# The inverse's Z by transposing T on TensorE and a copy on ScalarE, in place of a third product

## The chip, the cores and the metric

The kernel runs on the 8 cores of one Trainium2 chip. Each core computes 64 of the 512 rows of the output, with no exchange between cores. A core has TensorE (PE, products), VectorE (DVE), ScalarE (ACT), GpSimd (POOL), and a queue (SP) from which transfers start. The metric is device time in microseconds of the slowest core, as the median of several runs.

## The reference, cut to what matters

One encoder layer: a bidirectional gated DeltaNet with 8 heads, a windowed attention, an output projection, a cross-attention into a memory, a gated feed-forward block and a norm. The change lies in the DeltaNet. For each head, direction and chunk of 64 positions it needs the inverse of a unit triangular matrix:

```python
m = jnp.where(tril_strict, jnp.einsum('bhncd,bhnsd->bhncs', k_beta, k) * decay, 0.0)
t_mat = lax.linalg.triangular_solve(eye + m, jnp.broadcast_to(eye, m.shape),
                                    left_side=True, lower=True, unit_diagonal=True)
u = jnp.einsum('bhncs,bhnsd->bhncd', t_mat, v_beta)
```

then the states are carried from chunk to chunk (the scan). Everything is float32.

## The kernel before, in words

A core runs 9 passes, `i` = 0 to 8: one for each head, and a ninth for the core's own rows in the backward direction. A pass handles four 128x128 matrices at once (`TILES` = 4, two chunks on the diagonal of each), so one tile of 128x512 holds all four and one PSUM bank takes their four products.

The inverse goes by doubling. `A` holds the off-diagonal matrices. `Z` starts (slot 12, event `tt`) as the inverse of the 2x2 blocks, `T` as its transpose, made by four transposes on TensorE (line 634) and a copy on ScalarE (line 810). Then come levels `e` = 1 to 5 (`LEVELS` = 6), and in each:

- event `y`: TensorE multiplies A by T (line 642, bank 4); VectorE masks the result to the blocks of this level and writes `Yt` (line 979);
- event `xt`: TensorE makes the product that updates T (line 648, bank 5; not in level 5), then the one that updates Z (line 649, bank 6). VectorE subtracts the first from T (line 983) and the second from Z (line 985).

T and Z are each other's transposes throughout. The inverse that the scan uses is Z after level 5.

The order of the work is written out by hand. `events(i)` gives one list of events for the pass, in 24 slots, and each engine walks the same list and does its part of each event, in order. Within a slot stand: one scan event of the head before (`r`, `u` or `sn`, lines 653, 661, 667 on TensorE), `raw` where there is one (VectorE takes finished projections out of PSUM), the stage of this head (`HEAD_STAGES`), and the fills. A fill (`dn`, lines 509 to 539) is a piece of the next head's input projection: about a dozen products with 272 columns or fewer. Heads 0 to 6 have fills: two or three in each of slots 0 to 12, and one in each of slots 13, 15, 17, 19 and 21. Level `e` has `y` in slot 11 + 2e and `xt` in slot 12 + 2e. In head 7 the fills are replaced by one tile of the z or q projection in each slot (lines 501, 502), and in the ninth pass by key and value projections (lines 509 to 512 and 714 to 716) in slots 9 to 23.

Every weight tile comes by transfer into a ring, is rounded by ScalarE to a high half (`w_hi`, line 484), and VectorE (for some tiles GpSimd) computes the low half (`w_lo`, line 491). Both are called through `ahead(n)`, two tiles before TensorE uses the tile, at the fill event that first belongs to a new tile. One such call falls into slot 15 of heads 0 to 6.

The scan of the head before needs, in turn, `r` on TensorE, `zb` on VectorE (line 989), `u` on TensorE, `nb` on ScalarE (line 814), `sn` on TensorE, and the state updates on VectorE (lines 1003, 1013).

Of the kernel before, what the change touches and what calls it, by code (L numbers as in the profile page):

```python
# [21 lines left out]
ACT = mybir.ActivationFunctionType  # L22
# [7 lines left out]
T = 512  # L30
# [170 lines left out]
               8: [("sq", 0)], 9: [("kn", 0)], 10: [("tr", 0)], 11: [("kq", 0)], 12: [("tt", 0)]}  # L201
HEAD_STAGES.update({11 + 2 * lv: [("y", lv)] for lv in range(1, LEVELS)})
HEAD_STAGES.update({12 + 2 * lv: [("xt", lv)] for lv in range(1, LEVELS)})


FILL_SLOTS = [s for s in range(13) for _ in range(3 if s == 9 else 2)] + [11 + 2 * lv for lv in range(1, LEVELS)]
# [135 lines left out]
def build(nc, a, out):  # L342
# [3 lines left out]
    def S(name):  # L346
        if name not in sem_of:
            sem_of[name] = ctx.enter_context(nc.semaphore(name))
        return sem_of[name]
# [166 lines left out]
    def tensor_dn(pe):  # L516
# [45 lines left out]
        for i in range(H + 1):  # L562
# [4 lines left out]
            def four(bank, f):  # L567
                for c in range(TILES):
                    ins = f(ps[bank][:, c * P:(c + 1) * P], c)
                return ins  # L570

            for kind, e in events(i):
# [70 lines left out]
                elif kind == "xt":  # L643
# [2 lines left out]
                        pe.wait_ge(S("zev"), 5 * i + e - 1)  # L646
                    if e < LEVELS - 1:
                        four(5, lambda o, c: pe.matmul(o, Z[:, c, :], B["Yt"][:, c, :], start=True, stop=True)).then_inc(S("t"), 1)  # L648
                    four(6, lambda o, c: pe.matmul(o, B["Yt"][:, c, :], Z[:, c, :], start=True, stop=True)).then_inc(S("x"), 1)  # L649
                elif kind == "r":  # L650
                    pe.wait_ge(S("s"), 7 * h + e)
                    t = e // 2
# [67 lines left out]
    def scalar_dn(act, ahead):  # L720
# [17 lines left out]
        for i in range(H + 1):  # L738
            par = i % 2
            flat = lambda t: t.rearrange("p c n -> p (c n)")  # L740
            for kind, e in events(i):
# [11 lines left out]
                elif kind == "gsum":  # L753
                    act.wait_ge(*once("gsum_mm"))
                    c0 = GT * 32
                    for dst, n in ((B["eg"], GT), (B["er"], TILES), (B["el"], CORES)):
                        ins = act.activation(dst[:, :, :].rearrange("p t h -> p (t h)"), ps[6][:, c0:c0 + n * H], ACT.Exp)
                        c0 += n * H
                    ins.then_inc(S("gexp"), 1)
                elif kind == "decay":  # L760
                    act.wait_ge(S("decay"), i + 1)
                    if i > 0:
                        act.wait_ge(S("es"), i)
                        act.wait_ge(S("at"), i)
                    act.activation(flat(B["E"][:, :, :]), ps[4][:, :], ACT.Exp).then_inc(S("decays"), 1)
                elif kind == "ev":
                    act.wait_ge(S("raw"), 2 * e + 2)
                    if e >= 2:
                        act.wait_ge(S("r"), 7 * (e - 1))
                    if e >= 1:  # L770
                        act.wait_ge(S("trv"), e)
                        act.wait_ge(S("own"), 2 * e)
                    w = lambda j: prm[:, A_CONV + 2 * 3 * H + j * H + e:A_CONV + 2 * 3 * H + j * H + e + 1]
                    mid = slice(HALO, HALO + OWN)
                    blocks = lambda t: t.rearrange("p (b n) -> p b n", b=CORES)
                    act.activation(blocks(B["kT"][:, e % 2, :]), B["raw_k"][:, :, mid], ACT.Copy, scale=w(1))
                    act.activation(blocks(B["vT"][:, :]), B["raw_v"][:, :, mid], ACT.Copy, scale=w(2))
                    act.activation(B["qown"][:, e, :], B["raw_q"][:, mid], ACT.Copy, scale=w(0)).then_inc(S("ctap"), 1)
                elif kind == "silu":
                    act.wait_ge(S("conv"), i + 1)  # L780
                    act.activation(B["kT"][:, par, :], B["kT"][:, par, :], ACT.Silu)
                    act.activation(B["qown"][:, i, :], B["qown"][:, i, :], ACT.Silu)
                    after(act_own, act, act.activation(B["vT"][:, :], B["vT"][:, :], ACT.Silu))
                    act.activation(B["sqb"][:, 0:T], B["kT"][:, par, :], ACT.Square)
                    act.activation(B["sqb"][:, T:T + OWN], B["qown"][:, i, :], ACT.Square).then_inc(S("sqr"), 1)
                    nc.scalar.preload_act_table_set(LN_EXP)
                elif kind == "sq":
                    act.wait_ge(S("sq"), i + 1)
                    if i > 0:
                        act.wait_ge(S("kn"), i)  # L790
                    act.activation(B["rn"][:, 0:T], ps[5][:, :], ACT.Ln, bias=eps[:, 0:1])
                    after(act_own, act, act.activation(B["rn"][:, T:T + OWN], ps[6][:, 0:OWN], ACT.Ln, bias=eps[:, 0:1]))
                    act.activation(B["rn"][:, :], B["rn"][:, :], ACT.Exp, scale=-0.5).then_inc(S("rn"), 1)
                    if i < H - 1:
                        nc.scalar.preload_act_table(ACT.Silu)
                elif kind == "tr":
                    if i >= 2:
                        act.wait_ge(S("u"), 8 * (i - 1))
                    if i < H:
                        act.wait_ge(S("trk"), i + 1)  # L800
                        for t in range(TILES):
                            ins = act.activation(B["kd"][:, par, t, :], ps[4][:, t * P:(t + 1) * P], ACT.Copy,
                                                 scale=B["er"][:, t, i:i + 1])
                        ins.then_inc(S("kd"), 1)
                    act.wait_ge(S("trv"), i + 1)
                    act.activation(flat(B["vt"][:, par]), ps[5][:, :], ACT.Copy).then_inc(S("vt"), 1)
                elif kind == "tt":
                    act.wait_ge(S("tt"), i + 1)
                    act.wait_ge(S("y"), 5 * i)
                    act.activation(flat(B["T"][:, :, :]), ps[5][:, :], ACT.Copy).then_inc(S("t0"), 1)  # L810
                elif kind == "u":
                    act.wait_ge(S("u"), 8 * h + e + 1)
                    dst = B["nb"][:, e % 2, :] if e < 7 else B["newf"][:, h, :]
                    act.activation(dst, ps[7][:, P:2 * P], ACT.Copy, scale=B["beta"][:, e // 2, h:h + 1]).then_inc(S("new"), 1)  # L814
                elif kind == "xs":
                    for k in (2 * e, 2 * e + 1):
                        act.wait_ge(S(f"xs_in{k // 8}"), 16)
                        act.activation(XS["xs"][:, k, 0, :], XS["xs_raw"][:, k, :], ACT.Copy, scale=gain(G_MIX, k))\
                            .then_inc(S("xs_hi"), 1)
                elif kind == "z":  # L820
                    ahead(N_Z + e + LEAD)
                elif kind == "xo":
                    act.wait_ge(S("raw"), 2 * H)
                    act.wait_ge(*once("rs_w"))
                    for part in range(4):
                        k8, src = slice(part // 2 * 8, part // 2 * 8 + 8), (xh, xl)[part % 2]
                        act.activation(xo[:, k8, part % 2, :], src[:, k8, TD - BLK + HALO:TD - HALO].bitcast(F32), ACT.Copy)\
                            .then_inc(S("xo"), 1)
                elif kind == "zev":
                    act.wait_ge(*once("rs_col"))  # L830
                    act.wait_ge(S("mm_done"), N_Q)
                    for b in range(2):
                        act.activation(XS["zq"][:, b * 512:(b + 1) * 512], ps[1 + b][:, :], ACT.Copy, scale=B["rs_o"][:, 0:1])\
                            .then_inc(S("zq_ev"), 1)
                elif kind == "q":
                    ahead(N_Q + e + LEAD)
                elif kind == "qout":
                    act.wait_ge(*once("z_mm"))
                    act.activation(XS["zs"][:, :, :].rearrange("p j d -> p (j d)"), ps[0][:, :], ACT.Silu).then_inc(S("zs_done"), 1)
                    nc.scalar.preload_act_table_set(LN_EXP)  # L840
                    act.wait_ge(S("mm_done"), N_SKV)
                    for b in range(2):
                        act.activation(XS["zq"][:, b * 512:(b + 1) * 512], ps[2 + b][:, :], ACT.Copy, scale=B["rs_o"][:, 0:1])\
                            .then_inc(S("zq_ev"), 1)
                elif kind == "skv":
                    ahead(N_SKV + e // 2 + LEAD)

    def vector_dn(dve, ahead):
# [13 lines left out]
        for i in range(H + 1):  # L862
# [4 lines left out]
            for kind, e in events(i):  # L867
# [112 lines left out]
                elif kind == "xt":  # L980
                    if e < LEVELS - 1:
                        dve.wait_ge(S("t"), 4 * i + e)
                        dve.tensor_tensor(B["T"][:, :, :], B["T"][:, :, :], quad(ps[5][:, :]), ALU.subtract).then_inc(S("tev"), 1)
                    dve.wait_ge(S("x"), 5 * i + e)
                    dve.tensor_tensor(Z[:, :, :], Z[:, :, :], quad(ps[6][:, :]), ALU.subtract).then_inc(S("zev"), 1)
                elif kind == "r":
                    dve.wait_ge(S("r"), 7 * h + e)
                    rows = slice((e % 2) * OWN, (e % 2 + 1) * OWN)
# [839 lines left out]
```

## Time and profile before

| | |
|---|---|
| median of 3 runs | 1217.84 us (1216.2 to 1219.39) |
| profiled execution: span of the slowest core | 1223.4 us |
| spans of its 8 cores | 1202.6 to 1223.4 us |
| PE busy | 1048.9 us, 86% of the span |
| DVE busy | 834.7 us, 68% |
| ACT busy | 638.1 us, 52% |
| POOL busy | 148.7 us, 12% |
| line 649, the Z products | x360, 50.6 us on PE |

The span is from the first to the last instruction on the slowest core of one profiled execution. The times of the runs are other executions. Busy time of an engine counts its own instructions; matmuls are pipelined and their ends are modelled, so differences of start times say more than the lengths printed beside them. "x8" is the count of instructions merged in one row: a product of two float32 matrices appears as two instructions, a transpose as one. The levels of the nine passes lie between about 105 and 615 us.

### The profile page before, as it was taken

What the parts mean: (1) busy time and instruction counts of PE and PEld (TensorE: products, weight loads), DVE (VectorE), ACT (ScalarE), POOL (GpSimd) and SP (SyncE); (2) the same over time, 40 slices, a digit from 0 to 9 for tenths busy, and PEclk for the clock granted to TensorE, in tenths of its full rate; (3) what the DMA queues carried; (4) which work ended last, traced back from release to release, by engine and by line L of the source; (5) the groups of instructions that cost most, each with busy time, mean ns of one, the idle gap of its engine ahead of it and who ended that gap; (6) DMA issues with size and microseconds to landing.
All of it is one profiled execution on the core that took longest, in us unless ns stands there. A gap on an engine that the chain in (4) does not pass through costs nothing.

```text
span 1223.4 us, 15477 instructions; the slowest of 8 cores (1202.6 to 1223.4 us)
## 1 busy us (share of the span) xinstructions
PE 1048.9 (86%) x5906; PEld 851.0 (70%) x5906; DVE 834.7 (68%) x1144; ACT 638.1 (52%) x901; POOL 148.7 (12%) x131
## 2 busy tenths in 40 slices
PE   5889799999899997788999876888888888888886
PEld 4879799999898986577987743545555545555453
DVE  5654655555655657687576576588888787777867
ACT  5532323242424243556134665577777676666756
POOL 4421212121213120202080000000000000000000
PEclk9989888888999999797999898798999998889988
DMA  9321111111212113876335598979999999999993
GB/s 289 104 78 53 52 53 52 53 53 52 57 48 78 47 49 89 281 219 207 109 100 140 144 311 246 311 245 338 332 336 324 328 340 328 325 339 327 333 334 120
DMA packets 64713, 233.24 MB, mean 191 GB/s; under 512 B 7232, under 2 KB 7488, under 8 KB 63296
## 3 DMA queue, kind: packets, MB, share of 16 engines
q1 hardware_dynamic: 64640, 232.25, 59.7%
q8 instruction: 47, 0.77, 0.3%
q14 instruction: 26, 0.21, 0.1%
HBM read 231.70 MB, written 0.52 MB: 190 GB/s over the span
## 4 chain that ended last, share of the span: by engine, by line
PE 45%; DVE 20%; DMA 13%; ACT 13%; issue 7%; POOL 1%; ACTq 0%; SPq 0%; DVEq 0%; POOLq 0%
DVE w_lo L491 9%; ACT w_hi L484 7%; PE ps L501 5%; DMA w_raw<-w_g 4%; DMA w_more<-w_g 4%; PE ps L509 4%; PE ps L502 4%; PE ps L512 4%; PE ps L510 4%; PE ps L642 3%; PE ps L649 3%; PE ps L648 3%; PE ps L1399 3%; DMA w_raw<-w_out 2%; DVE kT L950 2%
## 5 line engine op out<-in xcount | busy, mean ns | idle before, releaser
L491 DVE TENSOR_TENSOR w_lo<-w_raw,w_hi 128x1024 fp32r<-128x1024 f32 (+1 forms) x258 | 306.7, 1202 | 139.7 <-ACT w_hi L484 138.4
L484 ACT ACTIVATE w_hi<-w_raw 128x1024 fp32r<-128x1024 f32 (+1 forms) x272 | 271.8, 1005 | 136.6 <-PE ps L539 49.5
L491 DVE TENSOR_TENSOR w_lo<-w_more,w_hi 128x1024 fp32r<-128x1024 f32 x160 | 191.2, 1223 | 29.0 <-ACT w_hi L484 27.4
L501 PE MATMUL ps<-w_hi,np 128*128 128x512 f32 x368 | 173.4, 471 | 29.3 <-DVE w_lo L491 26.3
L484 ACT ACTIVATE w_hi<-w_more 128x1024 fp32r<-128x1024 f32 x160 | 167.9, 1058 | 42.9 <-PE ps L502 26.1
L509 PE MATMUL ps<-xhl,w_hi 128*128 128x272 f32 x512 | 160.5, 330 | 24.4 <-DVE w_lo L491 19.5
L502 PE MATMUL ps<-w_lo,np 128*128 128x512 f32 x368 | 154.8, 421 | 0.0
L501 PEld LDWEIGHTS ps<-w_hi,np 128*128 128x128 f32 x368 | 75.8, 206 | 100.6 <-DVE w_lo L491 75.8
L510 PE MATMUL ps<-xhl,w_hi 128*128 128x272 f32 x512 | 145.1, 301 | 0.0
L509 PEld LDWEIGHTS ps<-xhl,w_hi 128*128 128x128 f32 x512 | 105.2, 205 | 25.0 <-issue 19.8
L512 PE MATMUL ps<-xhl,w_lo 128*128 128x272 f32 x512 | 111.3, 301 | 0.0
L510 PEld LDWEIGHTS ps<-xhl,w_hi 128*128 128x128 f32 x512 | 105.2, 205 | 0.0
L501 PE MATMUL ps<-w_hi,hp 128*128 128x512 f32 x176 | 79.1, 450 | 10.6 <-DVE w_lo L491 9.7
L512 PEld LDWEIGHTS ps<-xhl,w_lo 128*128 128x128 f32 x512 | 86.4, 204 | 0.0
L502 PEld LDWEIGHTS ps<-w_lo,np 128*128 128x128 f32 x368 | 76.1, 207 | 11.6 <-issue 0.5
L814 ACT ACTIVATE nb<-ps,beta 128x128 f32<-128x128 f32 x56 | 20.3, 363 | 104.9 <-PE ps L661 104.5
L502 PE MATMUL ps<-w_lo,hp 128*128 128x512 f32 x176 | 70.2, 399 | 0.0
L501 PEld LDWEIGHTS ps<-w_hi,hp 128*128 128x128 f32 x176 | 33.5, 190 | 49.5 <-DVE w_lo L491 40.4
L649 PE MATMUL ps<-Z,Yt 128*128 128x128 f32 x360 | 50.6, 286 | 0.4
L642 PE MATMUL ps<-T,A 128*128 128x128 f32 x360 | 50.6, 286 | 0.1
L661 PE MATMUL ps<-zb,Z 128*128 128x128 f32 x128 | 30.4, 322 | 20.7 <-DVE zb L989 11.5
L491 POOL TENSOR_TENSOR w_lo<-w_raw,w_hi 128x768 fp32r<-128x768 f32 x14 | 26.3, 1879 | 175.0 <-ACT w_hi L484 175.0
(323 smaller groups left out, 1897.1 us busy)
## 6 DMA issues: line engine op xcount, KB each, us to landing
w_more<-w_down SPq DMA_DIRECT2D x54, 512.0 KB, 15.6
w_more<-w_up SPq DMA_DIRECT2D x50, 512.0 KB, 18.6
w_raw<-w_dn SPq DMA_DIRECT2D x64, 384.0 KB, 3.1
w_more<-w_g SPq DMA_DIRECT2D x48, 512.0 KB, 16.5
w_raw<-w_g SPq DMA_DIRECT2D x40, 512.0 KB, 17.0
w_raw<-w_up SPq DMA_DIRECT2D x38, 512.0 KB, 18.0
w_raw<-w_down SPq DMA_DIRECT2D x34, 512.0 KB, 15.3
w_raw<-w_out SPq DMA_DIRECT2D x32, 512.0 KB, 7.1
```

The lines of the kernel that those rows point to most:

```text
L484: act.activation(w_hi[:, n % R_W, 0:wide(n)], raw_tile(n), ACT.Copy).then_inc(S("hi_done"), 1)
L491: engine.tensor_tensor(w_lo[:, n % R_W, 0:wide(n)], raw_tile(n), w_hi[:, n % R_W, 0:wide(n)].bitcast(F32), ALU.subtract).then_inc(lo_done( ...
L501: pe.matmul(ps[bank][:, :], x_own, parts[0][:, c0:c0 + 512], start=start, stop=False)
L502: return pe.matmul(ps[bank][:, :], x_own, parts[1][:, c0:c0 + 512], start=False, stop=stop)
L509: pe.matmul(o, wh, h_, start=start and clears, stop=False, skip_group_check=skip)
L510: pe.matmul(o, wh, l_, start=False, stop=False, skip_group_check=skip)
L512: ins = pe.matmul(o, wl, h_, start=False, stop=stop, skip_group_check=skip)
L642: four(4, lambda o, c: pe.matmul(o, B["A"][:, c, :], B["T"][:, c, :], start=True, stop=True)).then_inc(S("y"), 1)
L648: four(5, lambda o, c: pe.matmul(o, Z[:, c, :], B["Yt"][:, c, :], start=True, stop=True)).then_inc(S("t"), 1)
L649: four(6, lambda o, c: pe.matmul(o, B["Yt"][:, c, :], Z[:, c, :], start=True, stop=True)).then_inc(S("x"), 1)
L661: pe.matmul(ps[7][:, P:2 * P], B["Z"][:, hp, e // 2, :], B["zb"][:, e % 2, :], start=True, stop=True)\
L1399: ins = pe.matmul(ps[7][:, (4 * i + c) * OWN:(4 * i + c + 1) * OWN], src[:, c * P:(c + 1) * P], ii, start=True, stop=True)
```

## The change

In levels 1 to 4 the product for Z and its update on VectorE are gone. In their place a new event `zt`, one slot after `xt` and behind the `y` of the next level, has TensorE transpose the four updated matrices of T into bank 6, and ScalarE copy the bank to Z. Level 5 is as before.

```diff
+for lv in range(1, LEVELS - 1):
+    HEAD_STAGES[13 + 2 * lv].append(("zt", lv))
...
                     if e < LEVELS - 1:
                         four(5, lambda o, c: pe.matmul(o, Z[:, c, :], B["Yt"][:, c, :], start=True, stop=True)).then_inc(S("t"), 1)
-                    four(6, lambda o, c: pe.matmul(o, B["Yt"][:, c, :], Z[:, c, :], start=True, stop=True)).then_inc(S("x"), 1)
+                    else:
+                        four(6, lambda o, c: pe.matmul(o, B["Yt"][:, c, :], Z[:, c, :], start=True, stop=True)).then_inc(S("x"), 1)
+                elif kind == "zt":
+                    pe.wait_ge(S("tev"), 4 * i + e)
+                    four(6, lambda o, c: pe.transpose(o, B["T"][:, c, :], ident)).then_inc(S("zt"), 1)
...
+                elif kind == "zt":
+                    act.wait_ge(S("zt"), 4 * i + e)
+                    act.activation(flat(B["Z"][:, par]), ps[6][:, :], ACT.Copy).then_inc(S("zev"), 1)
...
                     if e < LEVELS - 1:
                         dve.wait_ge(S("t"), 4 * i + e)
                         dve.tensor_tensor(B["T"][:, :, :], B["T"][:, :, :], quad(ps[5][:, :]), ALU.subtract).then_inc(S("tev"), 1)
-                    dve.wait_ge(S("x"), 5 * i + e)
-                    dve.tensor_tensor(Z[:, :, :], Z[:, :, :], quad(ps[6][:, :]), ALU.subtract).then_inc(S("zev"), 1)
+                    else:
+                        dve.wait_ge(S("x"), i + 1)
+                        dve.tensor_tensor(Z[:, :, :], Z[:, :, :], quad(ps[6][:, :]), ALU.subtract).then_inc(S("zev"), 1)
```

The semaphore `tev` counts updates of T, `zev` those of Z, and `yev` masks of y. As before, `y` of level e + 1 waits for `tev`, and `xt` of level e + 1 for `yev` and `zev`. In `events(i)` the stage of a slot stands ahead of its fill, so on ScalarE the copy of `zt` stands ahead of the fill's `ahead` call in slots 15, 17, 19 and 21.

## Rows read from the trace of the kernel before

**Rows 1.** The core list: span of each core, mean granted TensorE clock.

```profile
core 0: 1223.4 us, clock 0.919
...
core 4: 1202.6 us, clock 0.950
core 5: 1215.8 us, clock 0.931
```

**Rows 2.** Page, part 4, the chain that ended last, shares by engine.

```profile
PE 45%; DVE 20%; DMA 13%; ACT 13%; issue 7%; POOL 1%; ACTq 0%; SPq 0%; DVEq 0%; POOLq 0%
```

**Rows 3.** Stretch, core 0: us; PE, PEld, DVE, ACT, POOL busy; PEclk, DMA, GB/s.

```profile
225.00:250.00 25.00, 25.00 (x187) 25.00 (x186) 15.38 (x32) 2.82 (x6) 0.00 (x0) 0.81 0.11 32
```

**Rows 4.** The same view and stretch, core 5.

```profile
225.00:250.00 25.00, 24.10 (x200) 23.49 (x200) 18.38 (x35) 5.62 (x11) 3.68 (x2) 1.00 0.11 33
```

**Rows 5.** Timeline of PE, core 5, head 2: start, length, what.

```profile
224.17 1.06 PE L648 MATMUL ps<-Yt,Z 128*128 128x128 f32 x8
225.06 1.06 PE L649 MATMUL ps<-Z,Yt 128*128 128x128 f32 x8
225.95 0.39 PE L661 MATMUL ps<-zb,Z 128*128 128x128 f32 x2
226.18 1.06 PE L642 MATMUL ps<-T,A 128*128 128x128 f32 x8
226.99 0.37 PE L509 MATMUL ps<-xhl,w_hi 128*128 128x272 f32 x1
...
228.04 1.13 PE L648 MATMUL ps<-Yt,Z 128*128 128x128 f32 x8
...
236.48 1.16 PE L648 MATMUL ps<-Yt,Z 128*128 128x128 f32 x8
```

**Rows 6.** Timeline of DVE, core 5, head 2; idle before in brackets.

```profile
225.26 0.69 DVE L983 TENSOR_TENSOR T<-T,ps 128x512 f32<-128x512 f32 x1 [0.54 <-PE ps L648]
...
227.88 0.95 DVE L491 TENSOR_TENSOR w_lo<-w_raw,w_hi 128x768 fp32r<-128x768 f32 x1
228.74 0.34 DVE L1003 SCALAR_TENSOR_TENSOR St<-St,el,ps 128x128 f32<-128x128 f32 x1
...
229.39 0.68 DVE L983 TENSOR_TENSOR T<-T,ps 128x512 f32<-128x512 f32 x1
...
235.74 0.68 DVE L979 TENSOR_TENSOR Yt<-ps,cst 128x512 f32<-128x512 f32 x1
```

**Rows 7.** Timeline of ACT, core 5, head 2.

```profile
226.64 0.83 ACT L484 ACTIVATE w_hi<-w_raw 128x768 fp32r<-128x768 f32 x1
```

**Rows 8.** Timeline of PE, core 0, head 0: transposes and what follows.

```profile
103.16 0.65 PE L634 MATMUL ps<-cst,Z 128*128 128x128 f32 x4
103.57 0.37 PE L509 MATMUL ps<-xhl,w_hi 128*128 128x272 f32 x1
```

**Rows 9.** Timeline of ACT, core 0, head 0: the copy of their result.

```profile
103.85 0.60 ACT L810 ACTIVATE T<-ps 128x512 f32<-128x512 f32 x1 [0.41 <-PE ps L634]
```

**Rows 10.** Timeline of PE, core 0, head 7: two y products in turn.

```profile
521.79 1.06 PE L642 MATMUL ps<-T,A 128*128 128x128 f32 x8
...
526.78 1.06 PE L642 MATMUL ps<-T,A 128*128 128x128 f32 x8
```

**Rows 11.** Timeline of DVE, core 0, head 7: one low-half tile.

```profile
523.50 1.22 DVE L491 TENSOR_TENSOR w_lo<-w_raw,w_hi 128x1024 fp32r<-128x1024 f32 x1
```

**Rows 12.** Timeline of ACT, core 0, head 7: its high half.

```profile
522.26 1.05 ACT L484 ACTIVATE w_hi<-w_raw 128x1024 fp32r<-128x1024 f32 x1
```

**Rows 13.** Timeline of PE, core 0, head 8: one key-value event, scan product.

```profile
587.04 0.39 PE L509 MATMUL ps<-xs,w_hi 128*128 128x320 f32 x1
...
589.06 0.38 PE L661 MATMUL ps<-zb,Z 128*128 128x128 f32 x2
```

**Rows 14.** Line 642, core 0: min/median/max ns, first and last start.

```profile
L642 PE MATMUL ps<-T,A x360: 273/275/377, 105.4 to 611.1; 128*128 128x128 f32 x180
```

**Rows 15.** Line 642, core 4: min/median/max ns, first and last start.

```profile
L642 PE MATMUL ps<-T,A x360: 272/275/377, 103.3 to 595.1; 128*128 128x128 f32 x180
```

## The prediction, made before the changed kernel was built or run

> **What bounds the kernel now.** I first read the list of cores, then the page's chain, then the busy shares of one stretch of a head, then that stretch instruction by instruction. The cores work alone; the time is that of the slowest. In the profiled execution that is core 0 with 1223.4 us, core 5 has 1215.8 and core 4 has 1202.6 [rows 1]. The chain that ended last is 45% TensorE, 20% VectorE [rows 2]. In the levels of head 2 TensorE is busy for 24.10 of 25.00 us on core 5 at a granted clock of 1.00, and for 25.00 of 25.00 on core 0 at 0.81 [rows 3, 4]. So there the order written out for TensorE is the clock of everything: what it issues and what it waits for adds up. VectorE has 18.38 of 25.00 and ScalarE 5.62 [rows 4]. I work on core 5, head 2, because its clock is whole.
>
> One level before is, in TensorE's order: T product 0.89 us (225.06 - 224.17), Z product 0.89 (225.95 - 225.06), one scan product 0.23 (226.18 - 225.95), the y product of the next level 0.81 (226.99 - 226.18), one fill of the next head's projection with the next scan product 1.05 (228.04 - 226.99). That makes 3.87 [rows 5]. TensorE waits nowhere in it, though VectorE has to finish T before y: T's update starts 1.09 after the T product's start and takes 0.69 [rows 5, 6], and the Z product with the scan product runs meanwhile (1.12 us).
>
> Does a delay there reach the end? From core 4 to core 0 the last y product moves from 595.1 to 611.1 us, by 16.0 [rows 14, 15], and the end by 20.8 [rows 1]. Nothing behind the heads swallows it, so I pass a delay on one for one.
>
> **The change part by part.** *Removed*: the third product of levels 1 to 4, 36 times (4 levels, 9 passes), 0.89 us of TensorE each [rows 5], and 36 updates of Z on VectorE, the same shape as T's 0.69 [rows 6].
>
> *Added*: 36 times four transposes. The same four, of Z, stand in slot 12: 0.41 us (103.57 - 103.16) [rows 8]. Then a copy on ScalarE, the same form as the first copy of T: it starts 0.69 after the first transpose (103.85 - 103.16) and takes 0.60 [rows 8, 9]. So TensorE itself issues 0.48 less a level, 17.3 us in all. The ends that I allow for the transposes are a quarter of four products, 0.22, which no row comes near, and four whole products, 0.89; I take the row, which has the very form (x4 instead of the x8 of a product).
>
> The row shows four transposes at 0.41 against four products at 0.89, 2.2 times faster [rows 5, 8]. The Trainium skill, "TensorE: Matmul & The Clock Gate", section Terms, calls the transpose mode four times faster for FP32. By that rule four take 0.22, 0.19 less, and 36 of them bring 6.8 us off the sum. I go by the row.
>
> *Exposed*: y of the next level still waits for the updated T, but the Z product that lay between is gone. T is ready 1.09 + 0.69 after the T product's start; TensorE starts 0.06 after VectorE's end (235.74 + 0.68 to 236.48) [rows 5, 6], so y starts at 1.84. TensorE has had 0.89 + 0.23 = 1.12 of work. It stands for 0.72. A product that has waited takes up to 0.10 longer (1.16 against 1.06) [rows 5]. A level is then 1.84 + 0.91 + 0.41 + 1.05 = 4.21 instead of 3.87: 0.34 more although 0.48 less is issued. In the later levels TensorE before also waited for the mask of y: three levels took 12.31 (236.48 - 224.17) [rows 5] where three at 3.87, one with a fill about 0.12 longer (it has two small products more, of 136 and 68 columns beside the 272 of line 509), make 11.73. These 0.58 vanish, since the transposes lie ahead of the fill and cover the mask. So three levels go from 12.31 to 12.75, +0.44, and the fourth is +0.2 by the same walk: +0.65 a head.
>
> *Who is queued behind the new wait*: ScalarE's copy stands in its queue ahead of the fill's `ahead`, that is ahead of the high half of a weight tile. In slot 15 there is such a tile in each of heads 0 to 6. Before, ScalarE took it at 226.64, straight after the scan's nb, for 0.83 [rows 7]. VectorE's low half (227.88), the two state updates (from 228.74) and then T's second update (229.39) come behind it in VectorE's own order: 1.51 from the low half to T [rows 6]. After, the transposes of level 1 begin at 224.17 + 1.84 + 0.91 = 226.92, the copy ends at 226.92 + 0.69 + 0.60 = 228.21, the high half at 229.04, the low half starts at 229.08, and T's second update at 229.08 + 1.51 = 230.59. Without this queue it would start 1.09 after the second T product: 224.17 + 4.21 + 1.09 = 229.47. So y of level 3 is 1.12 later, once a head, in heads 0 to 6. The tile itself is needed two tiles later; only VectorE's order makes it hurt.
>
> *The copy itself* is hidden: the next T product reads Z 0.69 + 0.60 + 0.06 = 1.35 after the first transpose, and TensorE has 0.41 + 1.05 = 1.46 of other work. The margin is only 0.11; if that cover were gone, the excess would be paid in each level. The last level keeps its third product and its update; VectorE's freed 24.8 us (36 x 0.69) and ScalarE's new 21.6 (36 x 0.60) cost and give nothing else in a stretch where both idle.
>
> *By head*, clock 1.00: heads 1 to 6, 6 x (0.65 + 1.12) = 10.6. Head 0 has no scan products: the stall is 0.23 longer a level, but its levels hold more of the waits for the mask, and no state update stands before T, so that the tile costs 0.8 instead of 1.12. I take 0.8 + 0.8 = 1.6. Head 7 has a z or q tile in every slot, also between T product and y, which covers T's update; a gain of 0.3 at first, but then each odd slot's queue is copy (0.69 + 0.60), high half 1.05 [rows 12], low half 1.22 [rows 11], T 0.69, y and transposes 0.81 + 0.41, with hand-overs some 5.2 to 5.5 us, against the 4.99 of a level now (526.78 - 521.79) [rows 10]: +0.5 in sum. In the ninth pass every slot holds a key-value event of 2.02 us (589.06 - 587.04) [rows 13], which covers T and leaves room for the copy: 4 x -0.48 = -1.9. Sum: 1.6 + 10.6 + 0.5 - 1.9 = +10.8 us.
>
> On core 5 that makes 1215.8 + 10.8 = 1226.6 of span. With TensorE at 0.81, as core 0 has it in head 2 [rows 3], its own pieces are longer and cover more of the same VectorE chain; the same walk, with those pieces divided by 0.81, gives 0.18 a level (-1.10 + 0.51 + 0.67 + 0.10) and about 0.6 for the tile, 1.3 a head instead of 1.77. If core 0 has three such heads it would go to 1223.4 + 9.4 = 1232.8. The profiled execution's span is 5.6 above the median of the runs shown, 1217.84 (what lies around the span isn't shown apart), and core 0's lower clock is in it; core 5 is near the median. I put the 10.8 on the median: **1228.6 us**, +0.9%.
>
> **The rivals.**
> 1. *TensorE's work is the price, and the wait hides* (faster). If T's update were done when TensorE reaches y, in all heads as in the ninth pass, the gain would be 36 x 0.48 = 17.3: 1200.5. For it: TensorE is 96 to 100% busy [rows 3, 4]. Against: T isn't ready until 1.84 and only 1.12 of work is left before y. It decides at 0.72 us more cover. 8%.
> 2. *The tile in ScalarE's queue doesn't hurt.* If the high half still comes in time (or VectorE's order has slack I don't see), 7 x 1.12 goes, and head 7 keeps its 0.3 gain: 10.8 - 7.8 - 0.8 = +2.2, 1220.0. For it: the tile is due two tiles later. Against: the order on VectorE in [rows 6]. 17%.
> 3. *The copy is late too* (slower still). If the copy lands 0.3 beyond its cover in the 28 levels of heads 0 to 6, +8.4: 1237.0. It decides at a landing 1.46 after the first transpose; the rows put it at 1.35. 8%.
> 4. *Transposes at 0.22*, a quarter of the products: each level 0.19 shorter, 36 x 0.19 = 6.8, so +4.0 and 1221.8. The rows of slot 12 speak against it. It is the rule of the Trainium skill named above. 3%.
>
> **How the numbers follow.** The forecast has 60%, with 1224 to 1233 as its own range (the stall's hand-overs, head 7 between -1 and +2, throttled cores); the rivals have 8, 17, 8 and 3%; 4% are left for a clock that behaves otherwise, evenly on both sides of no change. What can't be told from no change is 0.3%, here 3.7 us. Faster by more: rival 1, and a part of the rest, 11%. Within: rival 2 nearly whole, 17%. Slower: the forecast, rivals 3 and 4, 72%. For 8 in 10 the range takes in rival 2 and most of rival 3: 1217 to 1236.
>
> **What would show it.** In the changed kernel: a wait of TensorE's line 642 for VectorE's T of some 0.7 a level in heads 0 to 6, longer in level 3; none in the ninth pass; T's second update directly behind a low half and two state updates; the three levels of head 2 on a core at clock 1.00 up from 12.31 to some 13.9; the ninth pass shorter by about 2; next to no wait of the T product for ScalarE's Z. If TensorE doesn't wait before y, the forecast is wrong at its root; if it waits but level 3 is like the others, rival 2 holds.

## The result and the profile after

The changed kernel takes 1229.08 us (median of 20 runs) against 1219.34 for the kernel before (20 runs). The ratio is 1.0075, with a 95% interval from 1.0058 to 1.0092: slower by 9.1 us of 1219. The forecast was 1228.6 on a base of 1217.84, +10.8. (The chip now and then runs with one die at a lower clock; the ratios leave such runs out, medians don't.)

The profiled execution has a span of 1226.3 us. From the page of the changed kernel, the busy line and the chain (before: TensorE 1048.9 us busy, and the chain [rows 2]):

```profile
PE 1024.5 (84%) x5762; PEld 821.3 (67%) x5762; DVE 811.8 (66%) x1108; ACT 658.6 (54%) x937; POOL 149.3 (12%) x131
...
PE 40%; DVE 21%; DMA 16%; ACT 14%; issue 8%; POOL 1%; SPq 0%; ACTq 0%; DVEq 0%; POOLq 0%
```

TensorE is busy for 24 us less, VectorE for 23 less (834.7 to 811.8), and the kernel is slower. The same 25 us of head 2 on core 5 as in [rows 4], in the changed kernel:

```profile
225.00:250.00 25.00, 21.14 (x169) 20.06 (x168) 14.18 (x31) 7.65 (x14) 2.56 (x2) 1.00 0.09 30
```

TensorE is busy for 21.14 us of it instead of 24.10, at the same clock of 1.00. What it does in the rest is in its timeline, core 5, head 2 (start, length, what, and in brackets the idle time before with its releaser). It stands against [rows 5]; line 650 is the T product, 644 the y product, 655 the transposes, 659 the scan product `r`:

```profile
223.76 1.06 PE L650 MATMUL ps<-Yt,Z 128*128 128x128 f32 x8
...
225.60 1.16 PE L644 MATMUL ps<-T,A 128*128 128x128 f32 x8 [0.56 <-DVE T L992]
226.59 0.60 PE L655 MATMUL ps<-cst,T 128*128 128x128 f32 x4
...
228.00 1.10 PE L650 MATMUL ps<-Yt,Z 128*128 128x128 f32 x8
229.86 0.49 PE L659 MATMUL ps<-St,kT 128*128 128x128 f32 x2 [0.76 <-DVE St L1013]
230.85 1.16 PE L644 MATMUL ps<-T,A 128*128 128x128 f32 x8 [0.49 <-DVE T L992]
```

Before, the y product came 2.01 us after the T product (224.17 to 226.18) with the Z product between, and no wait. Now it comes 1.84 after (223.76 to 225.60), and TensorE waits for VectorE's T. In the second level it waits twice: the scan product `r` for a state update (0.76), then y for T (0.49); y comes 2.85 after the T product at 228.00. VectorE and ScalarE in the same levels, to be held against [rows 6] and [rows 7] (line 992 updates T, 493 makes a low half, 486 a high half, 819 is the new copy):

```profile
224.85 0.69 DVE L992 TENSOR_TENSOR T<-T,ps 128x512 f32<-128x512 f32 x1 [0.54 <-PE ps L650]
...
228.59 0.96 DVE L493 TENSOR_TENSOR w_lo<-w_raw,w_hi 128x768 fp32r<-128x768 f32 x1 [1.11 <-ACT w_hi L486]
229.47 0.34 DVE L1013 SCALAR_TENSOR_TENSOR St<-St,el,ps 128x128 f32<-128x128 f32 x1
...
230.11 0.68 DVE L992 TENSOR_TENSOR T<-T,ps 128x512 f32<-128x512 f32 x1
```

```profile
227.23 0.60 ACT L819 ACTIVATE Z<-ps 128x512 f32<-128x512 f32 x1 [1.78 <-PE ps L655]
227.72 0.83 ACT L486 ACTIVATE w_hi<-w_raw 128x768 fp32r<-128x768 f32 x1
```

The high half starts at 227.72, behind the copy (before: at 226.64, 2.47 after the T product; now 3.96 after). The low half, the state update and T's second update follow it one behind the other, the latter at 230.11. The whole of line 644's waits on core 5, from the list of that line:

```profile
L644 PE MATMUL ps<-T,A x360: 272/275/377, 102.8 to 606.3; 128*128 128x128 f32 x180
...
  DVE T L992: 39.6, 60
```

39.6 us, where before TensorE waited 0.3 for T. (A wait is listed for the weight load and for the product, so each appears twice: about 20 us of time.)

Where the time went, from the start of each head's first y product on core 5 in the two traces:

| us on core 5 | before | after | difference | forecast |
|---|---|---|---|---|
| head 0, to head 1 | 60.89 | 61.82 | +0.9 | +1.6 |
| heads 1 to 5, to the next, each | 55.08 | 57.03 | +1.95, five times +9.75 | +1.77, +8.85 |
| head 6, to head 7 | 62.71 | 64.83 | +2.1 | +1.8 |
| head 7, its first y to its fifth | 21.59 | 21.80 | +0.2 | +0.5 |
| from there to the ninth pass | 45.04 | 43.34 | -1.7 | none |
| ninth pass, levels 1 to 4 with the last transposes | 28.00 | 26.16 | -1.8 | -1.9 |
| sum | | | +9.4 | +10.8 |

The last start used is that of the fifth y product; 0.41 for the transposes behind it is added in the last line. The 9.4 agrees with the 9.1 of the timed runs. It isn't seen in core 5's whole span, which is 1215.8 us before and 1215.2 after: what lies ahead of the first y product and behind the last one differs by more than the change, from core to core in one execution (103 to 108 us ahead and 608 to 616 behind in the trace of the kernel before). Between the first and the last y product the difference stands on every core that ran heads 1 to 5 at clock 1.00 (core 4 before left out, which is under the stretch before the ninth pass below): 493.6 to 494.0 us on five cores before, 502.7 to 503.3 on all eight after.

### The profile page after: what moved, and what is told of

The parts are those of the page before. It is cut to its first block, busy times and chain, and to the rows that moved or that the text cites. A ratio compares the mean times of both kernels' runs of the same rounds, so it can differ in the third digit from the quotient of the medians.

```text
span 1226.3 us, 15189 instructions; the slowest of 8 cores (1215.2 to 1226.3 us)
## 1 busy us (share of the span) xinstructions
PE 1024.5 (84%) x5762; PEld 821.3 (67%) x5762; DVE 811.8 (66%) x1108; ACT 658.6 (54%) x937; POOL 149.3 (12%) x131
## 4 chain that ended last, share of the span: by engine, by line
PE 40%; DVE 21%; DMA 16%; ACT 14%; issue 8%; POOL 1%; SPq 0%; ACTq 0%; DVEq 0%; POOLq 0%
DVE w_lo L493 9%; ACT w_hi L486 7%; DMA w_more<-w_g 7%; PE ps L503 5%; PE ps L644 4%; PE ps L504 4%; PE ps L511 3%; PE ps L514 3%; PE ps L512 3%; DMA w_raw<-w_g 3%; PE ps L1409 2%; DMA w_raw<-w_dn 2%; DMA w_raw<-w_out 2%; PE ps L650 2%; DVE kT L959 2%
## 5 line engine op out<-in xcount | busy, mean ns | idle before, releaser
L511 PE MATMUL ps<-xhl,w_hi 128*128 128x272 f32 x512 | 156.2, 323 | 23.0 <-DVE w_lo L493 18.8
L512 PE MATMUL ps<-xhl,w_hi 128*128 128x272 f32 x512 | 141.4, 294 | 0.0
L511 PEld LDWEIGHTS ps<-xhl,w_hi 128*128 128x128 f32 x512 | 100.6, 196 | 24.3 <-issue 19.5
L514 PE MATMUL ps<-xhl,w_lo 128*128 128x272 f32 x512 | 108.6, 294 | 0.0
L512 PEld LDWEIGHTS ps<-xhl,w_hi 128*128 128x128 f32 x512 | 100.4, 196 | 0.0
L514 PEld LDWEIGHTS ps<-xhl,w_lo 128*128 128x128 f32 x512 | 82.9, 194 | 0.0
L819 ACT ACTIVATE Z<-ps 128x512 f32<-128x512 f32 x36 | 21.6, 599 | 97.5 <-PE ps L655 97.5
L644 PEld LDWEIGHTS ps<-T,A 128*128 128x128 f32 x360 | 43.6, 191 | 22.9 <-DVE T L992 22.7
L988 DVE TENSOR_TENSOR Yt<-ps,cst 128x512 f32<-128x512 f32 x45 | 31.1, 691 | 32.0 <-PE ps L644 31.8
```

The costliest lines, as they stand in the source:

```text
L511: pe.matmul(o, wh, h_, start=start and clears, stop=False, skip_group_check=skip)
L512: pe.matmul(o, wh, l_, start=False, stop=False, skip_group_check=skip)
L514: ins = pe.matmul(o, wl, h_, start=False, stop=stop, skip_group_check=skip)
L644: four(4, lambda o, c: pe.matmul(o, B["A"][:, c, :], B["T"][:, c, :], start=True, stop=True)).then_inc(S("y"), 1)
L988: dve.tensor_tensor(B["Yt"][:, :, :], quad(ps[4][:, :]), over(col(C_LEVEL + e * P)), ALU.mult).then_inc(S("yev"), 1)
```

## The experiments

All ratios are against the kernel before, run on the same chip; e1 to e4 share one series of it and e5 to e7 another.

**e1, the tile ahead of the copy.** In the changed kernel, on ScalarE alone:

```diff
                 elif kind == "zt":
+                    if e == 1 and i < H - 1:
+                        ahead(N_DN + (i + 1) * KD // 2 + 7 + LEAD)
                     act.wait_ge(S("zt"), 4 * i + e)
```

> The changed kernel, but in slot 15 of heads 0 to 6 ScalarE rounds the high half of the weight tile before the copy of Z instead of behind it. Theory (the tile stuck behind the copy delays T's second update through VectorE's order): the step from the second to the third y product falls from 5.25 us to the 4.3 of the other levels, 7 times about 0.95, so the time falls by some 6.8 us to about 1222, +0.25% against the kernel before. Rival (the order on ScalarE doesn't matter, the long level has another cause): unchanged, +0.75%.

Measured: 1222.77 us, ratio 1.0040 (1.0027 to 1.0053). TensorE's second and third y product in head 2, then ScalarE and VectorE beside them:

```profile
228.77 1.16 PE L644 MATMUL ps<-T,A 128*128 128x128 f32 x8 [0.56 <-DVE T L994]
...
233.06 1.16 PE L644 MATMUL ps<-T,A 128*128 128x128 f32 x8 [0.56 <-DVE T L994]
```

```profile
228.52 0.83 ACT L486 ACTIVATE w_hi<-w_raw 128x768 fp32r<-128x768 f32 x1
230.40 0.60 ACT L821 ACTIVATE Z<-ps 128x512 f32<-128x512 f32 x1 [1.05 <-PE ps L655]
```

```profile
230.57 0.95 DVE L493 TENSOR_TENSOR w_lo<-w_raw,w_hi 128x768 fp32r<-128x768 f32 x1
...
232.31 0.69 DVE L994 TENSOR_TENSOR T<-T,ps 128x512 f32<-128x512 f32 x1
```

The high half is back behind nb, the copy waits for the transposes anyway, T's second update stands at its earliest, and the step from the second to the third y is 4.29 us instead of 5.25, the same in heads 1 to 5 (head 0: 4.60 to 4.29, head 6: 5.73 to 4.32). Added up over the seven heads that is 6.5 us. In the time 0.35% shows, 4.3 us. On core 5 two stretches that the edit doesn't touch are longer here: from head 0's levels to head 1 (45.81 against 44.87) and from head 7's levels to the ninth pass (45.99 against 43.34), the latter with a granted clock of 0.57 in five microseconds where the changed kernel has 1.00. The tile was worth what the forecast said, and rival 2 falls: the order on ScalarE did hurt.

**e2, work put into the wait.** The changed kernel with four transposes that nobody reads, behind the T product:

```diff
                         four(5, lambda o, c: pe.matmul(o, Z[:, c, :], B["Yt"][:, c, :], start=True, stop=True)).then_inc(S("t"), 1)
+                        four(6, lambda o, c: pe.transpose(o, Z[:, c, :], ident))
```

> The changed kernel with four transposes more in each of levels 1 to 4, put between the T product and the next y; nobody reads their result. 0.41 us of work each at clock 1.00. Theory (TensorE stands there for 0.56 us in heads 0 to 6, waiting for VectorE's T): free in the 28 levels of heads 0 to 6, where the wait before y shrinks from 0.56 to about 0.15; paid in the 8 levels of the last two passes, +3.3 us, together about +1.0% against the kernel before. Rival (TensorE's own work is the price everywhere): 36 times 0.41, +14.8 us, about +2.0%.

Measured: 1230.15 us, ratio 1.0099 (1.0084 to 1.0114). TensorE, core 5, head 2, third and fourth level (line 651 is the added work, 656 the transposes of the change):

```profile
233.79 1.16 PE L644 MATMUL ps<-T,A 128*128 128x128 f32 x8 [0.49 <-DVE T L993]
...
236.41 1.06 PE L650 MATMUL ps<-Yt,Z 128*128 128x128 f32 x8
237.30 0.60 PE L651 MATMUL ps<-cst,Z 128*128 128x128 f32 x4
237.74 0.39 PE L674 MATMUL ps<-nb,kd 128*128 128x128 f32 x2
238.24 1.16 PE L644 MATMUL ps<-T,A 128*128 128x128 f32 x8
```

The added transposes take 0.44 us (237.30 to 237.74), and the distance from T product to y is 1.83, what it was without them. Head after head the steps are those of the changed kernel to 0.02 us: 28 times 0.44 us of TensorE for nothing. In the ninth pass a level goes from 6.55 to 6.99, 1.8 us for the pass. In head 7, where I had expected to pay too, the levels grow by only 0.25 on seven cores (21.80 to 22.05; core 5 has 21.10, after a head 6 that took 1.4 longer), so the work is nearly free there as well. The time rises by 0.24% over the changed kernel, 3 us; the rest of that is within the intervals of the two ratios. So in heads 0 to 6 TensorE's work is not the price, and rival 1, which needed that, falls with it.

**e3, the new form in the last two passes only.** The event `zt` and the missing product hang on `by_transpose(i)`; the semaphore counts follow.

```diff
+def by_transpose(i):
+    return i >= H - 1
...
-                    else:
+                    if e == LEVELS - 1 or not by_transpose(i):
                         four(6, lambda o, c: pe.matmul(o, B["Yt"][:, c, :], Z[:, c, :], start=True, stop=True)).then_inc(S("x"), 1)
```

> The kernel before in passes 0 to 6, the changed form (transposes and copy) only in head 7 and the ninth pass. Theory (the form loses only where nothing lies between the T product and y): those two passes were 1.5 and 1.85 us shorter in the changed kernel, so 1216, -0.27% against the kernel before. Rival (the form costs everywhere, the two passes looked shorter by chance): 8 levels at +0.3, +0.2%.

Measured: 1216.05 us, ratio 0.9983 (0.9970 to 0.9996). Heads 0 to 6 have the steps of before to 0.01 us; a level of the ninth pass is 6.55 instead of 7.00. The sign is the theory's. The size expected was too large: I had taken head 7 at -1.5, and that was the stretch behind its levels, 43.34 us in the changed kernel, 45.34 here.

**e4, a fill between T product and y.**

```diff
-FILL_SLOTS = [s for s in range(13) for _ in range(3 if s == 9 else 2)] + [11 + 2 * lv for lv in range(1, LEVELS)]
+FILL_SLOTS = [s for s in range(13) for _ in range(1 if s > 9 else 2)] + list(range(13, 22))
```

> The changed kernel with the 32 fills of a head laid out otherwise: one instead of two or three in slots 9 (two there) to 12, and one in each of slots 13 to 21, so that a fill of about 0.9 us stands between each T product and the next y. Theory (the exposed update of T is the loss): the 0.56 us wait before y goes in 28 levels, the weight tile's call leaves slot 15, and the time falls by 28 x 0.56 + 6.8 = 22 us at most, to 1207, -1.0% against the kernel before. Rival (slots 9 to 12 need their fills, since GpSimd's two steps for Z and the normalisation lie there): the waits come back there, about half of the gain is left, 1218, -0.1%.

Measured: 1223.44 us, ratio 1.0048 (1.0030 to 1.0065), little better than the changed kernel. TensorE, core 5: slots 11 and 12 of head 2, then the second and third y product; VectorE and GpSimd beside:

```profile
220.66 0.49 PE L667 MATMUL ps<-zb,Z 128*128 128x128 f32 x2 [1.19 <-DVE zb L999]
221.52 0.66 PE L636 MATMUL ps<-cst,Z 128*128 128x128 f32 x4 [0.38 <-POOL Z L1104]
...
226.95 1.14 PE L644 MATMUL ps<-T,A 128*128 128x128 f32 x8
...
231.42 1.12 PE L644 MATMUL ps<-T,A 128*128 128x128 f32 x8
```

```profile
218.53 1.82 DVE L493 TENSOR_TENSOR w_lo<-w_raw,w_hi 128x768 fp32r<-128x768 f32 x1 [0.43 <-ACT w_hi L486]
...
226.79 0.95 DVE L493 TENSOR_TENSOR w_lo<-w_raw,w_hi 128x768 fp32r<-128x768 f32 x1
```

```profile
218.25 1.28 POOL L1103 TENSOR_TENSOR Z<-A,cst 128x512 f32<-128x512 f32 x1 [2.68 <-DVE A L976]
219.61 1.86 POOL L1104 TENSOR_TENSOR Z<-cst,Z 128x512 f32<-128x512 f32 x1
```

The wait before y is gone, as expected: no bracket at 226.95 and 231.42. But a level now holds two fills and takes 4.46, and the slots that gave theirs don't get shorter: from the fifth y to the next head's first it is 38.3 to 39.7 us, against 39.09. There TensorE now waits 1.19 for zb and 0.38 for GpSimd's Z. The zb update stands behind a low half that takes 1.82 us instead of the 0.95 of the same form at 226.79, and GpSimd's own step beside it takes 1.86 where its usual is 1.3. The rival had the place right, though it expected half of the gain to stay.

**e5, T updated in halves, with e1.** The chain itself made shorter. The first two T products go to bank 5, the others to bank 6, and y starts on the first half (its third product waits for the second):

```diff
-                    four(5, lambda o, c: pe.matmul(o, Z[:, c, :], B["Yt"][:, c, :], start=True, stop=True)).then_inc(S("t"), 1)
+                    for c in range(TILES):
+                        ins = pe.matmul(ps[5 + c // 2][:, c * P:(c + 1) * P], Z[:, c, :], B["Yt"][:, c, :], start=True, stop=True)
+                        if c % 2:
+                            ins.then_inc(S("t"), 1)
...
+                    for b in range(2):
+                        dve.wait_ge(S("t"), 8 * i + 2 * e - 1 + b)
+                        two_c = slice(2 * b, 2 * b + 2)
+                        dve.tensor_tensor(B["T"][:, two_c, :], B["T"][:, two_c, :], quad(ps[5 + b][:, :])[:, two_c, :],
+                                          ALU.subtract).then_inc(S("tev"), 1)
```

> The changed kernel with the high half of slot 15's tile ahead of the copy (as in e1), and T's update cut in two: the first two T products go to bank 5, the other two to bank 6, VectorE updates T in two halves of 128x256, and the next y starts on the first half. Theory (what the change exposes is the latency from the T product through VectorE's update to y): the first half is ready some 0.9 us after the T product's start, before TensorE comes to y at 1.12, so the 0.56 us wait goes almost whole; a level takes 3.6 to 3.8 us instead of 4.3, and 28 levels bring 14 to 19 us against e1: about 1206, -1.0% against the kernel before. Rival (the wait is the fixed hand-over between engines, or VectorE's two smaller updates take as long as one): less than 5 us, 1218 or more, +0.0% or above.

Measured: 1212.27 us, ratio 0.9911 (0.9867 to 0.9954), with runs from 1198.8 to 1218.9. The spread goes with the cores' mean granted clock: in the run of 1198.8 no core is below 0.936, in those of 1202 to 1208 some are at 0.92, in those of 1212 to 1219 some at 0.89 to 0.91. Why the clock differed is open. TensorE, core 5, head 2, from the third T product, and VectorE's two halves:

```profile
226.36 1.06 PE L655 MATMUL ps<-Yt,Z 128*128 128x128 f32 x8
...
227.48 1.16 PE L647 MATMUL ps<-T,A 128*128 128x128 f32 x8
...
229.89 1.09 PE L655 MATMUL ps<-Yt,Z 128*128 128x128 f32 x8
```

```profile
227.00 0.87 DVE L1003 TENSOR_TENSOR T<-T,ps 128x256 f32<-128x256 f32 x2 [1.39 <-PE ps L655]
```

From T product to y it is now 1.12 us (226.36 to 227.48), which is TensorE's own work and no wait; the two halves together take 0.87. A level is 3.57 to 3.78 us, the first 3.22, and the levels of a head 14.33 from first to fifth y, against 17.94 in the changed kernel and 16.52 before. Against e1 (16.97) that is 18.5 us over the seven heads, at the upper end of what was expected. The wait was latency that a smaller piece shortens, not a fixed hand-over. That two banks are needed for it was not tried.

**e6, head 7 as well.** As e5, and in head 7 ScalarE too takes its tile ahead of the copy:

```diff
+                    if i == H - 1:
+                        ahead(N_Z + 13 + 2 * e + LEAD)
```

> As e5_halves_two_banks, and in head 7 too ScalarE rounds the slot's z or q tile before it copies Z. Theory (in head 7 the tile's high half behind the copy made the step from the second to the third y product 5.73 us where it was 4.99): that step falls to about 5.0, the head gains 1 to 1.5 us, another -0.1%. Rival (head 7 is held by VectorE's low halves): no difference to e5.

Measured: 1201.50 us, ratio 0.9855 (0.9836 to 0.9874). In the changed kernel the second and third y product of head 7, and the copy, the high half, the low half and T's update that lie between, were:

```profile
520.02 1.16 PE L644 MATMUL ps<-T,A 128*128 128x128 f32 x8
...
525.75 1.16 PE L644 MATMUL ps<-T,A 128*128 128x128 f32 x8
```

```profile
521.65 0.60 ACT L819 ACTIVATE Z<-ps 128x512 f32<-128x512 f32 x1 [1.16 <-PE ps L655]
522.15 1.05 ACT L486 ACTIVATE w_hi<-w_raw 128x1024 fp32r<-128x1024 f32 x1
```

```profile
523.23 1.23 DVE L493 TENSOR_TENSOR w_lo<-w_raw,w_hi 128x1024 fp32r<-128x1024 f32 x1 [1.32 <-ACT w_hi L486]
...
525.02 0.68 DVE L992 TENSOR_TENSOR T<-T,ps 128x512 f32<-128x512 f32 x1
```

and in e6 the two y products, and the tile now ahead of the copy:

```profile
498.64 1.06 PE L647 MATMUL ps<-T,A 128*128 128x128 f32 x8
...
503.74 1.06 PE L647 MATMUL ps<-T,A 128*128 128x128 f32 x8
```

```profile
499.11 1.05 ACT L486 ACTIVATE w_hi<-w_raw 128x1024 fp32r<-128x1024 f32 x1
500.17 0.60 ACT L830 ACTIVATE Z<-ps 128x512 f32<-128x512 f32 x1
```

The step falls from 5.73 to 5.10 (5.53 in e5), head 7's levels from 21.80 to 19.45 (20.88 in e5). This kernel beats both: 17.7 us below the kernel before, 2.2% below the changed one. That it beats e5 isn't shown. The distance of the medians, 10.8 us, is mostly that of the clocks: runs whose cores all had 0.93 or more took 1198.8 in e5 and 1198.4 and 1198.9 here. In the traces the 1.4 us gained in head 7's levels are lost behind them: from head 7's first y to the ninth pass five of e5's cores need 64.3 us, and six of e6's 66.3 to 66.6. Core 5, with 66.88 in e5 and 63.79 in e6, is no fair sample of either.

**e7, e3 with head 7's tile ahead of the copy.** The added lines of e6 in the kernel of e3.

> The kernel before in passes 0 to 6 and the changed form in the last two, as in e3, with ScalarE's tile ahead of the copy in head 7. Theory: head 7's levels, 21.8 us in e3, come to about 20.5, so another 1 to 1.5 us, 1214, -0.25 to -0.3% against the kernel before. Rival (VectorE's low halves hold head 7): as e3, -0.17%.

Measured: 1215.45 us, ratio 0.9977 (0.9947 to 1.0007). Head 7's levels go from 21.80 to 19.74, more than expected, and its second step from 5.73 to 5.20. But the stretch behind them is 46.8 to 47.0 us on all eight cores, where e3 has 45.0 to 46.5, mostly 45.2, at a granted clock of 0.6 to 0.7 in some 15 of these microseconds, so most of it is lost again. The ratio can't tell this kernel from e3 nor from no change.

## Why the prediction was right, and where its steps missed

- *The number.* 1229.08 lies 0.5 from 1228.6, but the base moved by 1.5, from the median of 3 runs to that of 20: the fair comparison is +9.1 against +10.8.
- *The wait before y.* Forecast: y 1.84 us after the T product, a level of 4.21. Measured: 1.84, and 4.24 (223.76 to 228.00). e2 and e5 show by adding work and by shortening the latency that it is a wait for VectorE and decides the seven heads. Confirmed.
- *The tile in ScalarE's queue.* Forecast 1.12 us a head, in all of heads 0 to 6, and T's second update 6.42 behind the T product (224.17 to 230.59). Measured 6.35 (223.76 to 230.11), and by e1 0.96 a head. Confirmed, 0.16 too large.
- *The rest of a head.* Forecast 0.65, measured 1.95 - 0.96 = 0.99. This is the term that was too small. Its first part is the three levels between the T products, +0.44 in the sum. In e1, where the tile is out of the way, they take 13.00 us against 12.31 before, +0.69: levels of 4.25, 4.50 and 4.25 where the forecast had 4.21, 4.33 and 4.21, so the longer fill costs about 0.25 more than the others and not 0.12. Its second part, from the fourth T product to the next head, got +0.2 and is +0.30. With this, heads 1 to 6 cost 11.9 instead of 10.6.
- *Head 0.* Its levels grew by 1.54 (15.41 to 16.95), the 1.6 of the sum; between levels and the next head 0.6 came back (45.47 to 44.87). In e1 and e2 that stretch is 45.81 and 45.56 on the same core, so it can't be put down to the change.
- *Head 7.* Forecast +0.5 by two terms. Measured +0.2: the first step gained 0.8 (6.20 to 5.39) where I had 0.3, the second lost 0.7 (4.99 to 5.73) by the queue that the forecast named. e7 changes that queue alone and has 5.20.
- *The ninth pass.* Forecast -1.9, measured -1.8: 6.55 or 6.54 a level instead of 7.00. From the changed kernel's timeline, its second and third level:

```profile
585.88 1.06 PE L644 MATMUL ps<-T,A 128*128 128x128 f32 x8
...
592.43 1.06 PE L644 MATMUL ps<-T,A 128*128 128x128 f32 x8
```

- *The copy.* Hidden in every level: nobody waited for line 819. It starts 0.64 after the first transpose, not 0.69. Rival 3 falls.
- *The transposes.* Four take 0.44 us in e2, against 0.89 for four products, so 2.0 times faster. The Trainium skill's "4× faster for FP32" ("TensorE: Matmul & The Clock Gate", Terms) is not what this form shows at the engine's issue, and rival 4 falls with it.
- *The stretch before the ninth pass, -1.7.* Not in the sum. It runs from head 7's fifth y product to the ninth pass's first, and its length goes with the granted clock. The same five microseconds of it, 30 us behind the fifth y, before and after, core 5 (the third value from the end of a row is the granted clock, ahead of DMA share and GB/s):

```profile
556.70:561.70 5.00, 4.43 (x19) 4.17 (x20) 1.22 (x1) 2.03 (x4) 0.00 (x0) 0.50 0.93 298
```

```profile
566.40:571.40 5.00, 3.50 (x27) 3.34 (x27) 2.32 (x5) 3.00 (x6) 0.00 (x0) 1.00 0.98 357
```

Before, they ran at 0.50, that is the 1.2 GHz level, and TensorE needed 4.43 us; after, they ran at 1.00 and it needed 3.50. In the five microseconds ahead of them TensorE was thinly busy in both, 2.46 and 2.60 us, at a clock of 0.98 and 1.00. It doesn't take another kernel to move this stretch. In e2 four cores have a stretch of 43.3 to 43.5 us and four one of 45.9 to 46.0. Two windows of core 1, with 46.01, and the same two of core 5, with 43.46, 15 and 30 us behind the fifth y:

```profile
555.80:560.80 5.00, 4.90 (x15) 3.60 (x15) 4.91 (x9) 4.56 (x9) 0.00 (x0) 0.50 0.79 209
570.80:575.80 5.00, 3.66 (x14) 3.40 (x15) 1.89 (x3) 3.03 (x5) 0.00 (x0) 0.58 0.95 349
```

```profile
555.00:560.00 5.00, 4.90 (x15) 3.60 (x15) 4.90 (x9) 4.59 (x9) 0.00 (x0) 0.50 0.88 215
570.00:575.00 5.00, 3.42 (x26) 3.26 (x27) 2.31 (x5) 3.00 (x5) 0.00 (x0) 1.00 1.00 331
```

Both cores spent the first window at 0.50, where VectorE is 98% busy. Only the second differs, 0.58 against 1.00, and with it the stretch, by 2.5 us. So the lower clock costs where TensorE is waited for, and the same instructions can meet it or not; no run changed the clock by itself. The kernel before has both too: 42.50 us on core 4, at 1.00 in the later window, and 45.0 to 45.2 on the seven others, at 0.50. The changed kernel had 43.3 to 43.5 on all eight, all at 1.00 in the later window, though five of them spent the earlier one at 0.50. How often each kernel draws which, one execution of each can't say.

Without this stretch the sum is +11.1, against 10.8 forecast. That is luck: the terms of heads 1 to 6 were 1.3 too small, and those of heads 0 and 7 together 1.0 too large.

- *Cores at 0.81.* The forecast let them lose less, 1.3 a head. In the changed kernel no core ran its heads at 0.81, so nothing here tests it. That core 0 ended at 1226.3 and not 1232.8 is for the same reason.
- *Passing on.* Heads and ninth pass +9.4, time +9.1. Taking a delay one for one was right, on thin evidence: it went by two cores, and what follows the last y product differs by up to 8 us between cores of that trace (608 to 616).

## What to carry to other kernels

A product that stands between a producer and the reader of its result can be worth its time as cover: before it is dropped, count what is left between the two (0.23 us here, the scan product) against the latency through the other engine (0.95 us here, from the T product's last issue to the next y), not against TensorE's busy share. Where the cover is gone, cutting the update into halves in two banks can give it back: a level of head 0 went from 4.28 to 3.57 in e5, below the 3.88 with the product. And a new wait on an in-order engine belongs behind what others need sooner: one line's place on ScalarE was worth 0.96 us a head.

## What the runs showed of the hardware that was not expected

A low half on VectorE (128x768) took 1.82 us instead of 0.95, and GpSimd's step on 128x512 1.86 instead of 1.3, when the two ran at the same time (e4, core 5, slot 11 of head 2). The same happens in heads 0 to 5 of that trace. The starts and lengths fit taking turns. The low half started at 218.53, while GpSimd's step from 218.25 ran until 219.53, and ended at 220.35, 0.82 after that step's end. GpSimd's next step, started at 219.61, ended at 221.47, 1.12 after the low half's end. The Trainium skill has a rule of this kind ("SBUF — State Buffer", SBUF: two separate sides): a VectorE instruction with two SBUF inputs and a GpSimd one that reads SBUF share one pair of ports, and whichever starts first keeps it for its whole instruction. These rows agree with it to some 0.15 us. Head 6 of the same trace has the other order and agrees too: the low half starts first, at 445.27, and takes its 0.95, while GpSimd's step from 445.51 takes 1.85. No run separated this from another cause.

The granted clock of TensorE was 0.58 in a window of one core and 1.00 in the same window of another, in one execution of one kernel (e2); 2.5 us of the stretch went with it. A difference of that size between two kernels has to be looked for in the clock first, and on more cores than one.
